# Pair work of an RWKV-7 time mix interleaved with the receptance projection, and eight low parts moved to GpSimd

### Which function is being tuned?

```python
xr, xw, xk, xv, xa, xg = [h + xx * mu[c] for c in range(6)]
r = xr @ w_rkv[0]; k = xk @ w_rkv[1]; v = xv @ w_rkv[2]
w = -softplus(-(w0 + tanh(xw @ w1) @ w2)) - 0.5
decay = exp(-exp(w))
a = sigmoid(a0 + (xa @ a1) @ a2)
g = sigmoid(xg @ g1) @ g2
kk = (k * k_k) / max(norm(k * k_k, per head), 1e-12)
k = k * (1 + (a - 1) * k_a);  b = kk * a
def step(S, inp):                       # scan over time, per head, S is 64 x 64
    S = S * d_t + (S @ -kk_t) b_t + v_t k_t
    return S, S @ r_t
y = group_norm(scan(step)) * ln_w + ln_b
bonus = sum(r * k * r_k, per head) * v
o = (y + bonus) * g
return o @ w_o
```

### What does the change do?

On TensorE the spreads go between the tiles of the first receptance slot; the couplings of pairs 0 and 1 and the first sum of r·k come ahead of the last receptance slot, and the other pairs' couplings, sums and turns are interleaved behind it. The key's inverse norm is computed earlier. VectorE normalises a in a loop of its own ahead of the pairs, and scales r, masks the couplings and forms r·k within the pairs' loop. ScalarE takes the decays at the chunks' ends pair by pair. Psum banks are given out anew. Behind the group norm GpSimd subtracts the high parts.

```diff
-        BANKS.update({R_GROUP + i: b for i, b in enumerate((0, 2, 6, 0))})
+        BANKS.update({6 + i: b for i, b in enumerate((4, 6, 0, 2, 6, 4, 0, 2))})
+        BANKS.update({R_GROUP + i: b for i, b in enumerate((6, 0, 6, 0))})
...
-        Z_BANKS = (4, 6)
+        Z_BANKS = (2, 2, 2, 2, 2, 2, 2, 0)
...
-                if 2 <= g < R_GROUP + 2:
+                if 2 <= g < 6:
                     pe.wait_ge(mix_evac, g - 1)
-                elif g == R_GROUP + 3:
-                    pe.wait_ge(r_scaled, 2)
+                elif g == 7:
+                    pe.wait_ge(kk_max, 1)
+                elif 8 <= g < R_GROUP + 2:
+                    pe.wait_ge(mix_evac, (5, 6, 8, 7, 9, 10, 11, 13)[g - 8])
+                elif R_GROUP + 2 <= g < G_GROUP:
+                    pe.wait_ge(r_scaled, 2 * (g - R_GROUP - 1))
                 elif g == G_GROUP:
+                    pe.wait_ge(z_ready, 16)
                     pe.wait_ge(kv_turned, PAIRS)
...
+                    if between and k < KT - 1:
+                        between(k)
...
+                elif p == 0:
+                    pe.wait_ge(kk_inv, 1)
+                    pe.wait_ge(mix_evac, 12)
...
-            pe.wait_ge(kk_inv, 1)
-            for s in range(4):
-                spread(2 * s)
-                spread(2 * s + 1)
-                project(6 + s, XR, s == 0, s == 3)
-
-            pe.wait_ge(a_normed, PAIRS)
...
-            for p in range(PAIRS):
+            def couplings(p):
                 pe.wait_ge(a_scaled, p + 1)
                 pe.wait_ge(bk_scaled, p + 1)
-                pe.wait_ge(r_scaled, max(p + 1, 6 if p else 1))
-                if p >= 2:
-                    pe.wait_ge(z_ready, 2 * p - 2)
+                pe.wait_ge(r_scaled, p + 1)
+                if p == 0:
+                    pe.wait_ge(mix_evac, 14)
+                elif p < PAIRS - 1:
+                    pe.wait_ge(z_ready, 2 * p)
+                else:
+                    pe.wait_ge(r_scaled, PAIRS)
...
-                if p >= 1:
-                    turn_bk(p - 1)
-                if p >= 2:
-                    sum_rk(p - 2)
-            turn_bk(PAIRS - 1)
-            sum_rk(PAIRS - 2)
-            sum_rk(PAIRS - 1)
+
+            spread(0)
+            spread(1)
+            project(6, XR, True, between=lambda k: spread(k + 2) if k + 2 < PAIRS else None)
+            project(7, XR, False)
+            project(8, XR, False)
+            couplings(0)
+            couplings(1)
+            sum_rk(0)
+            project(9, XR, False, True)
+            couplings(2)
+            sum_rk(1)
+            couplings(3)
+            sum_rk(2)
+            couplings(4)
+            sum_rk(3)
+            turn_bk(0)
+            couplings(5)
+            sum_rk(4)
+            turn_bk(1)
+            turn_bk(2)
+            couplings(6)
+            sum_rk(5)
+            turn_bk(3)
+            turn_bk(4)
+            couplings(7)
+            sum_rk(6)
+            turn_bk(5)
+            turn_bk(6)
+            sum_rk(7)
+            turn_bk(7)
             project(10, XG, True, True)
...
+            def ends(p):
+                for lo, hi, first, step in ((0, PCHUNKS, C - 1, C), (PCHUNKS, PCHUNKS + SEQS, PCHUNKS * C + STEPS - 1, STEPS)):
+                    act.activation(dend[:, p, lo:hi], sw[:, p, first:first + (hi - lo - 1) * step + 1:step], ACT.Exp,
+                                   scale=-E_HALF).then_inc(ends_ready, 1)
...
+            act.wait_ge(kk_max, 1)
+            act.activation(tmp[3][0:HEADS, :T], tmp[3][0:HEADS, :T], ACT.Sqrt).then_inc(kk_root, 1)
             for s in range(4):
                 x_hi_tile(XR, 2 + s)
...
             for p in range(PAIRS):
-                if p in (2, 4, 6):
-                    split(7 + p // 2)
+                if p in (1, 3, 5):
+                    split(8 + p // 2)
                 decay(p)
-                if p >= 1:
-                    decay_r(p - 1)
...
+                ends(p)
+                decay_r(p)
...
+            for p in range(PAIRS):
+                pool.wait_ge(ohi_ready, p + 1)
+                pool.tensor_tensor(olo[:, p, :NY], tmp[2 + p % 4][:, :NY], ohi[:, p, :NY].bitcast(F32),
+                                   ALU.subtract).then_inc(olo_ready, 1)
...
+            for p in range(PAIRS):
+                a_norm(p)
+                if p == 4:
+                    split(7)
+            dve.wait_ge(mix_evac, 10)
+            dve.wait_ge(bk_padded, 1)
+            for p in range(PAIRS):
+                if p in (1, 3, 5):
+                    split(8 + p // 2)
+                pair_front(dve, p)
+                if p >= 1:
+                    pair_back(dve, p - 1)
+                    r_decayed(p - 1)
+                if p >= 2:
+                    take_z(p - 2)
+                    take_rk(p - 2)
+            pair_back(dve, PAIRS - 1)
+            r_decayed(PAIRS - 1)
+            take_z(PAIRS - 2)
+            take_rk(PAIRS - 2)
+            dve.wait_ge(a_scaled, PAIRS)
+            mixed(XG, 0)
+            mixed(XG, 1)
+            take_z(PAIRS - 1)
+            take_rk(PAIRS - 1)
+            split(11)
+            dve.wait_ge(rk_sum, PAIRS - 1)
+            mixed(XG, 2)
+            dve.wait_ge(rk_sum, PAIRS)
+            mixed(XG, 3)
+            for p in range(PAIRS):
                 low(XG, p)
                 if p + 4 < KT:
                     mixed(XG, p + 4)
...
-            def low_o(p):
-                dve.wait_ge(ohi_ready, p + 1)
-                dve.tensor_tensor(olo[:, p, :NY], tmp[2 + p % 4][:, :NY], ohi[:, p, :NY].bitcast(F32),
-                                  ALU.subtract).then_inc(olo_ready, 1)
-
             for p in range(PAIRS):
                 t = tmp[2 + p % 4][:, :NY]
+                if p >= 4:
+                    dve.wait_ge(olo_ready, p - 3)
...
-                if p:
-                    low_o(p - 1)
...
-            low_o(PAIRS - 1)
             project_dve(dve, "wo", 2)
```

More of the change, by code:

```diff
@@ L622, in build_program @@
         BANKS.update({GATE_GROUP + i: b for i, b in enumerate((4, 0, 2, 4))})
-        Z_BANKS = (4, 6)
-        MIXED = {XK: (4, 5, 4, 5), XR: (4, 5, 4, 5), XG: (4, 5, 2, 3), XV: (4, 5, 2, 3)}
+        Z_BANKS = (2, 2, 2, 2, 2, 2, 2, 0)
+        MIXED = {XK: (4, 5, 4, 5), XR: (4, 5, 4, 5), XG: (2, 3, 4, 5), XV: (4, 5, 2, 3)}
         AHEAD = {XW: mixed_w, XA: mixed_a}
@@ L799, in open_group, with project @@
                 return BANKS[g]
-            def project(slot, ver, fresh, final=False, shift=0):
+            def project(slot, ver, fresh, final=False, shift=0, between=None):
                 pe_slot_wait(pe, MIXB + slot)
@@ L872, in sum_rk @@
                 if p == 0:
-                    pe.wait_ge(r_scaled, PAIRS)
-                pe.matmul(PS[0:HEADS, 0, :T], con[:, K_SEL + 16 * p:K_SEL + 16 * p + 16], tmp[p % 2][:, RD],
+                    pe.wait_ge(a_normed, PAIRS)
+                pe.matmul(PS[0:HEADS, 4, :T], con[:, K_SEL + 16 * p:K_SEL + 16 * p + 16], tmp[4 + p % 2][:, RD],
                           start=(p == 0), stop=(p == PAIRS - 1)).then_inc(rk_sum, 1)
@@ L879, in turn_bk @@
                     pe.wait_ge(kv_turned, p)
+                else:
+                    pe.wait_ge(r_scaled, 6)
                 for c in range(CHUNKS):
@@ L882, in turn_bk @@
                         rows = slice(HD * hh, HD * hh + HD)
-                        last = pe.matmul(PS[rows, 2 + c // 8, (c % 8) * HD:(c % 8 + 1) * HD],
+                        last = pe.matmul(PS[rows, 6 + c // 8, (c % 8) * HD:(c % 8 + 1) * HD],
                                          bk[rows, p, c, :, :].rearrange("p h t -> p (h t)"),
@@ L896, in mix_pe @@
                         rows = slice(HD * hh, HD * hh + HD)
-                        last = pe.matmul(PS[rows, Z_BANKS[p % 2] + c // 8, (c % 8) * 64:(c % 8) * 64 + 64],
+                        last = pe.matmul(PS[rows, Z_BANKS[p] + c // 8, (c % 8) * 64:(c % 8) * 64 + 64],
                                          bk[rows, p, c, :, :].rearrange("p h t -> p (h t)"),
@@ L1213, in mix_act @@
                 evac(6 + s, [(sw[:, m, PAD:], ACT.Sigmoid, vec[:, m, V_W0:V_W0 + 1], False) for m in (2 * s, 2 * s + 1)])
-            split(6)
             x_hi_tile(XR, KT - 2)
             x_hi_tile(XR, KT - 1)
+            split(6)
             for s in range(4):
@@ L1220, in mix_act, with keep_bk @@
                 if s == 1:
-                    act.wait_ge(kk_max, 1)
-                    act.activation(tmp[3][0:HEADS, :T], tmp[3][0:HEADS, :T], ACT.Sqrt).then_inc(kk_root, 1)
-            split(7)
+                    split(7)
             for p in range(PAIRS):
-                if p in (2, 4, 6):
-                    split(7 + p // 2)
+                if p in (1, 3, 5):
+                    split(8 + p // 2)
                 decay(p)
-                if p >= 1:
-                    decay_r(p - 1)
[L1230 to L1233, removed]
+                ends(p)
+                decay_r(p)
+            def keep_bk(p):
```

(47 more changed lines are left out.)

### What did one profiled run look like?

The page is one execution under the profiler, slowest core; times in us unless marked ns, Lnnn a source line. Parts: engine busy times, 40 slices in busy tenths (PEclk is TensorE's granted clock), DMA queues, the critical chain, the costliest instruction groups (busy, mean ns, idle before and its releaser), DMA issues.

```text
span 1458.8 us, 28480 instructions
## 1 busy us (share of the span) xinstructions
PE 1392.3 (95%) x11742; PEld 1350.0 (93%) x11742; DVE 857.1 (59%) x1294; ACT 584.8 (40%) x757; POOL 14.0 (1%) x28
## 2 busy tenths in 40 slices
PE   5999999698799998999999999999999999999997
PEld 5999999686689986899999999999999999999997
DVE  4555544776869366665555555555456867555543
ACT  5333333477344333353333344333333235333332
POOL 0000000300000000000000000000000000000000
PEclk9999999898799899899999999999999999999999
DMA  5333334232125211144443454443444444444342
GB/s 224 130 140 137 135 128 148 103 118 87 59 71 170 73 42 62 58 145 144 144 146 131 145 180 146 145 144 117 148 167 145 145 145 145 144 148 156 126 145 98
DMA packets 44220, 188.98 MB, mean 130 GB/s; under 512 B 15888, under 2 KB 17296, under 8 KB 28016
## 3 DMA queue, kind: packets, MB, share of 16 engines
q1 hardware_dynamic: 44144, 187.89, 37.5%
HBM read 182.65 MB, written 5.22 MB: 129 GB/s over the span
## 4 chain that ended last, share of the span: by engine, by line
PE 90%; DVE 4%; ACT 3%; issue 2%; POOL 1%; DMA 1%; SPq 0%; ACTq 0%; DVEq 0%
PE psum L335 48%; PE psum L367 22%; PE psum L811 5%; PE psum L505 4%; ACT w_hi L246 1%; PE psum L1046 1%; PE psum L997 1%; PE psum L972 1%; PE psum L883 1%; PE psum L1066 1%; DMA w_raw<-in_gu 1%; PE psum L1030 1%; PE psum L897 1%; PE psum L1015 1%; PE psum L1079 1%
## 5 line engine op out<-in xcount | busy, mean ns | idle before, releaser
L251 DVE TENSOR_TENSOR w_lo<-w_raw,w_hi 128x2048 fp32r<-128x2048 f32 (+1 forms) x188 | 388.4, 2066 | 238.4 <-ACT w_hi L246 238.0
L335 PE MATMUL psum<-x_hi,w_hi 128*128 128x322 f32 (+2 forms) x1600 | 499.9, 312 | 19.1 <-DVE x_lo L298 17.5
L246 ACT ACTIVATE w_hi<-w_raw 128x2048 fp32r<-128x2048 f32 (+1 forms) x188 | 326.0, 1734 | 459.0 <-PE psum L335 227.0
L335 PE MATMUL psum<-x_hi,w_lo 128*128 128x322 f32 (+2 forms) x1600 | 500.6, 313 | 0.0
L335 PE MATMUL psum<-x_lo,w_hi 128*128 128x322 f32 (+2 forms) x1600 | 500.5, 313 | 0.0
L335 PEld LDWEIGHTS psum<-x_hi,w_hi 128*128 128x128 f32 x1600 | 303.8, 190 | 20.7 <-issue 17.3
L335 PEld LDWEIGHTS psum<-x_hi,w_lo 128*128 128x128 f32 x1600 | 302.7, 189 | 0.0
L335 PEld LDWEIGHTS psum<-x_lo,w_hi 128*128 128x128 f32 x1600 | 301.8, 189 | 0.3
L367 PE MATMUL psum<-h_hi,w_lo 128*128 128x322 f32 (+2 forms) x704 | 219.8, 312 | 0.0
L367 PE MATMUL psum<-h_lo,w_hi 128*128 128x322 f32 (+2 forms) x704 | 219.2, 311 | 0.0
L367 PE MATMUL psum<-h_hi,w_hi 128*128 128x322 f32 (+2 forms) x704 | 218.8, 311 | 0.0
(11 more groups left out here) (206 smaller groups left out, 1366.1 us busy)
## 6 DMA issues: line engine op xcount, KB each, us to landing
w_raw<-in_gu SPq DMA_DIRECT2D x88, 1024.0 KB, 4.8
w_raw<-in_down SPq DMA_DIRECT2D x64, 704.0 KB, 4.1
w_raw<-in_mix SPq DMA_DIRECT2D x16, 1024.0 KB, 4.8
w_raw<-in_scin SPq DMA_DIRECT2D x12, 1024.0 KB, 4.7
w_raw<-in_wo SPq DMA_DIRECT2D x4, 1024.0 KB, 4.8
w_raw<-in_scout SPq DMA_DIRECT2D x4, 1024.0 KB, 4.8
s<-in_wkv SPq DMA_DIRECT2D x8, 256.0 KB, 3.4
out_wkvs<-s SPq DMA_DIRECT2D x8, 256.0 KB, 2.0
```

The lines of the kernel that those rows point to most:

```text
L246: act.activation(whi[par][:, :tiles * P], raw[par][:, :tiles * P], ACT.Copy).then_inc(hi_ready, 1)
L251: dve.tensor_tensor(wlo[par][:, :n], raw[par][:, :n], whi[par][:, :n].bitcast(F32), ALU.subtract).then_inc(lo_ready, 1)
L335: last = pe.matmul(PS[:, banks[j], :n], w[:, (2 * k + j) * P:(2 * k + j + 1) * P], v[:, k, :n], start=(k == 0 and i == 0), stop=(k == KT - ...
```

### What were the times without the change?

| | |
|---|---|
| time, median of 3 runs (lowest to highest) | 1461.81 us (1461.13 to 1462.18) |
| the profiled execution's own time | 1460.54 us |
| its span in the profile, mean granted clock | 1458.8 us, 0.973 |
| PE busy | 1392.3 us (95%) |
| DVE busy | 857.1 us (59%) |
| ACT busy | 584.8 us (40%) |
| POOL busy | 14.0 us (1%) |
| PE, DVE, ACT busy between 340 and 430 us (sum of nine windows) | 78.4, 67.4, 38.1 us |
| PE's share of the chain that ended last | 90% |

### What did the forecast say?

VectorE's pair work and TensorE's couplings and turns were taken to alternate as the limit ahead of the gate projection; overlapping them saves 13 us, GpSimd's subtractions 2.5 us, together 15.5 us: 1446 us, range 1437 to 1456.

### Faster or slower?

The kernel now needs 2.3% more time.

| | before | after |
|---|---|---|
| time, median (lowest to highest) | 1461.47 us (1459.09 to 1462.18) | 1494.16 us (1493.06 to 1495.92) |
| span in the profile, mean granted clock | 1458.8 us, 0.973 | 1494.1 us, 0.962 |
| DVE busy | 857.1 us | 854.7 us |
| ratio after to before (95% interval) | | 1.0228 (1.021 to 1.0245) |

The change made the kernel 2.3% slower, some 33 us. VectorE's work is the same within 3 us, so the time went into waiting and into a slower clock of TensorE.

What follows compares the result with a forecast made beforehand.

Steps and rivals of the forecast that it cites:

- the busy sums: First spread to gate projection: PE's work estimated at 66 us, DVE's about 60 us; overlapped, the stretch can end near 408 us.
- 66 us of TensorE: First spread to gate projection: receptance matmuls 31 us, 704 small ones 26 us, spreads and sums of rk some 9 us.
- 60 us of VectorE: DVE's 67 us busy between 340 and 430 us becomes about 60 us before the gate's first tiles are ready.
- the strongest way to the other side: Interleaved programs' in-order waits block one another; half clock grows the receptance from 31 to 62 us: 1477 us; slower 0.07.
- 13 us were counted for the pair work: First spread to gate projection: 16 us on offer, 13 counted, for the last pair's chain and PE's half clock remain.
- running below VectorE's pace as forecast: Behind the group norm: GpSimd's nearest row, 931 ns a tile, is below DVE's new two operations, so it keeps up.
- The saving was put at 2.5 us: Behind the group norm: DVE drops eight subtractions of 495 ns, 4.0 us in all, of which 2.5 us count.

### Why was the prediction wrong?

**The main cause.** The kernel became 33 us slower (1494.16 against 1461.47 us, ratio 1.0228) because the new orders of the engines' programs make VectorE and TensorE wait for each other in turns ahead of the gate projection, which starts 33.2 us later. From the first spread to the gate projection TensorE does the same 929 records as before, but it is idle for 30.9 us instead of 10.1 and busy for 88.5 us instead of 74.1, at a granted clock of 0.74 instead of 0.84. The largest part is around receptance slots 8 and 9. They use the psum banks of slots 6 and 7, so they wait until VectorE has scaled r of pairs 1 and 3; and they stand ahead of the couplings of pairs 0 and 2, which VectorE waits for before it goes on. The receptance, which before ran underneath VectorE's pairs, became serial with them: two waits of VectorE of 11.5 and 11.7 us, and of TensorE of 4.1 and 8.9 us ahead of the same slots. Behind TensorE's waits both slots began at a clock of 0.50 and took 9.9 and 10.0 us. With VectorE's order alone changed, so that it masks the first couplings only behind r of pair 3, the kernel took 1476.31 instead of 1494.16 us, 17.9 of the 33 us.

**The other two shares.** With all spreads ahead of the first receptance slot instead of one behind every six of its matmuls, the kernel took 1486.87 us. VectorE had waited 18.1 us for spreads that came 3.4 us apart, and the granted clock had stood at 0.50, the lower of its two levels (1.2 GHz), from 340 to 365 us with TensorE busy without a pause; with the spreads out of the slot it was 1.00 (2.4 GHz) from 355 us on. How much of the gain is the clock and how much VectorE's earlier start was not separated. This order and VectorE's later masking together gave 1469.40 us. With ScalarE's copies of the turned pairs moved ahead of the gate's inputs as well (and one weight slot's split moved into the pairs' loop), it was 1460.73 us, a ratio of 0.999 (0.998 to 1.0): the whole loss is accounted for by three orders, and no operation had to be taken out.

**The step that failed.** The forecast of 1446 us (1437 to 1456) set the end of the stretch from the first spread to the gate projection by the busy sums: 66 us of TensorE and 60 us of VectorE, "overlapped", to end near 408 us. The overlap failed: the stretch ended at 458.9 us. VectorE's sum was right (60.6 us); TensorE's 66 us, priced at full clock, became 88.5 us, with 30.9 us of waiting beside them. Busy sums bound a stretch only from below. Whether work overlaps is set by the waits in each program, and these stand in the diff: VectorE masks the couplings of pair 2 in the round in which it scales r of pair 3, and TensorE makes those couplings behind the slot that waits for that very r. Walking one such circle would have given a full slot, 7.7 us at full clock, plus the couplings, 1.5 us, as lost twice; the two waits measured 11.5 and 11.7 us, the rest mostly because the slots began at half clock. That in-order waits can block one another was named as the strongest way to the other side, but with a chance of 0.07, and priced by a half clock of the whole receptance (1477 us) instead of by the waits.

**In-order engines.** From 377.3 to 388.8 us VectorE stood at the masking of pair 0. Behind the masking, its r·k product and a weight slot's low part comes the sum of decays of pair 3, which began only at 392.4 us; with the masking moved back alone it began at 381.1 us, while TensorE ran slot 8. The Trainium skill, "PSUM — Partial Sum Buffer", section "Engine vs sequencer instructions", says that the queues of ScalarE, VectorE and GpSimd are strictly first in, first out. The traces agree.

**The gain that was forecast is not there even with the orders mended.** 13 us were counted for the pair work. With all three orders changed the gate projection starts at 425.2 us, against 425.7 us before, and the ratio of 0.999 is no lower than the 0.9988 that GpSimd's part alone gave. TensorE is busy for 72.3 us of that stretch, at a clock of 0.89, where 66 us were counted, and still waits 18 us ahead of the gate projection: 4.2 us for the evacuation ahead of the first spread, 4.1 us for scaled r ahead of slot 8, 3.4 us for masked couplings, 3.0 us for ScalarE's copies, 1.9 us for the gate's first low part, and 1.3 us in two small ones. VectorE's longest wait there is another order that no run changed: pair 1 stands behind the low part of weight slot 8, and from 352.5 to 362.1 us (9.7 us) VectorE waits there for ScalarE's high part, which ScalarE makes only when TensorE is through with slot 6; the 4.1 us wait for scaled r comes behind it. A second reason why the pairs may not pack more tightly was likewise only argued, not tried: the spreads, the receptance, the couplings, the turns and the sums of r·k hold all eight psum banks, so that couplings and turns mostly have one buffer each, and each waits for the engine that empties it.

**What was right.** GpSimd keeps up behind the group norm, though not by running below VectorE's pace as forecast: 1096 ns a tile, above the 931 ns of its nearest row, where VectorE's two remaining operations come 1.07 us apart. No wait for GpSimd shows in TensorE's matmuls behind it. The saving was put at 2.5 us. With this part alone on the kernel before, the time fell by 1.8 us (ratio 0.9988, 0.9978 to 0.9997), so the sign was right, and 2.5 us lies within that interval. The Trainium skill, "GPSIMD Engine Reference", section "Elementwise — side-by-side cycle accounting", gives GpSimd 1.96 times VectorE's time for an addition of 2,048 elements; here it is 1096 against 495 ns, 2.2 times, for 322 elements.

**What stays small.** Of the 35.3 us in the profiles, 33.2 lie ahead of the gate projection. Gate and values take 39.7 us instead of 37.2, the chain of the chunks up to the group norm's spreads 1.0 us more, and the spreads behind it 1.3 us less.

### What carries over to other kernels?

Where two in-order engines feed each other, write their programs side by side and walk each wait back to what releases it: a long operation that waits for round n of the other engine, and stands ahead of what that engine needs in the same round, runs alone, whatever the busy sums say. When such a kernel gets slower, change the order on one engine only, by one or two rounds, and see which wait goes: here this moved no work and brought back 18 of 33 us. A helper's small matmuls need a look at the granted clock as well as at the busy share: 10.00 us busy in 10 us held 25 records at 0.50 where it had held 62 at 1.00.

### What did the hardware show that was not expected?

With one spread (a stationary operand of 16 rows, two records of 762 ns) behind every six receptance matmuls, the granted clock stayed at 0.50 for some 25 us while PE showed no idle time. The clock had been down to 0.52 in the 1.6 us ahead of the first spread, in which TensorE waited. It rose when the slots ran without spreads: by 365 us in the kernel after, from 355 us on with the spreads moved ahead of the slot. What it is about the spreads in the slot that goes with the low clock was not separated.
